# Rebuilding the second mixer of a two-layer decoder kernel: ordered blocks, heads in pairs on both partition halves

## The chip, the cores and the metric

The kernel runs on one core of one Trainium2 chip. The metric is device microseconds of one execution. A core has TensorE (PE in the profile, its weight loads are PEld), VectorE (DVE), ScalarE (ACT), GpSimd (POOL) and SyncE (SP), which here issues every DMA.

## The reference, cut to what matters

256 tokens of width 1024 pass two layers, each a mixer and then a mixture of experts. The second mixer is sparse attention with 16 query heads in 4 groups; three branches share the queries, and their outputs are weighted by gates:

```python
kv = einsum('bsd,de->bse', rmsnorm(x_mid, kv_norm), kv_w)      # 6 parts of 4 groups x 64
k_cmp, v_cmp = compress(kv[0]), compress(kv[1])                # 15 blocks; silu(blk @ w1) @ w2
q = partial_rope((h @ w_q)[..., :1024]); gates = sigmoid((h @ w_q)[..., 1024:])
o_c = softmax(q @ k_cmp * scale, masked) @ v_cmp               # and the same for
o_s, o_w = ...                                                 # selected and window keys
out = (gates[0] * o_c + gates[1] * o_s + gates[2] * o_w) @ w_out
h = h + hier_moe(rmsnorm(h))                                   # 32 experts, 2 of one group per token
```

With 256 tokens every causal key block is selected and the window covers all, so both remaining branches are causal attention over all tokens, each with its own keys and values.

## The kernel before

Every instruction is placed by hand: one program per engine, with semaphore counts between them. **Weights** come through a ring of 6 slots of 2 MB; load n goes to slot n % 6, and SP issues it once the counter `used` says that load n - 6 has been read. `SPLIT` lists the loads of the mixers. Each is multiplied as three fp32r products (high part times high part, and the two cross terms): `hi_quarter` (L430, ACT) copies a quarter of a load to the one buffer `hi_N`, `lo_quarter` (L443, DVE) subtracts it in place, and `rows` (L1529, PE) runs 8 steps k of 6 matmuls of 512 columns (L1541), one pair of steps per quarter. `rows` calls `between(k)` ahead of step k, so that other PE work can stand inside a block.

**The experts** (`moe`, L1695 on PE) run in 8 steps of 4 experts, 12 MB each: gates, ups, downs. The first two steps are special: of step 0 the downs, and of step 1 the ups, don't lie in the ring but in spare places (`spare`, `spare_down`, `spare_up`) that are filled in `load_moe` (L497) by `spare_start` (L511) and `spare_rest` (L521), which SP reaches in its program order, between the gate loads of step 1 and its downs. In layer 1 `spare_all` (4 MB) is issued in `spare_rest`, behind the second gate load of step 1, which waits for the last output projection.

**The second mixer** on PE (L1873 to L2009): transposes of h (L1471); block 8 (compressed keys and values, load 52); KVc transposes (L1880); block 9 with the compression matmuls (L1893, 64 by 64 tiles, load 53) inside its steps 0 to 3; its second product (L1903); block 10; gate products (L1914); blocks 11 and 12 (queries, loads 56 and 57). After them, one after the other: 24 transposes of keys and queries (L1935), copied by both engines into `QT`, which holds each head on 64 partitions and zeros (GpSimd memsets, L631 to L635) on the other 64; the scores against the compressed keys (L1958, head by head); their softmax on DVE (L1394 to L1404); 32 transposes of it (L1968) and 8 copies of 15 partitions (L1436).

Then the **head loop** over 32 steps u (16 heads for tokens 0 to 127 with 128 keys, 16 heads for tokens 128 to 255 with 256 keys), in three stages on four engines:

```python
for u in range(T * NH):                  # PE
    if u and u + 2 < T * NH:
        scores(u + 2)                    # L1951 per branch, mask L1952
    if u >= 3 and u % 2:
        outputs(u // 2 - 1)              # a pair of heads: L1989, L1995
    turned(u)                            # transposes L1978
```

DVE runs `normalise(u)` (L1419 to L1422), then `maxima(u + 2)` (L1412); ACT runs `exps(u + 2)` (L842), then the copy `evac(u)` (L850). After it come the output projections `rows(13)` and `last_rows(14)` (L1508) with the router inside, and `moe(1)`.

## Time and profile before

| | us |
|---|---|
| three runs: median (lowest, highest) | 786.35 (784.41, 787.15) |
| the profiled execution: its time, and its span | 785.64, 783.7 |

| engine | busy us (share of the span) |
|---|---|
| PE | 653.1 (83%) |
| PEld | 446.6 (57%) |
| DVE | 295.2 (38%) |
| ACT | 197.8 (25%) |
| POOL | 12.9 (2%) |

The page cuts the span into 40 slices of 19.6 us; a digit is the busy share of a slice in tenths. The experts of layer 0 fill slices 7 to 17, the second mixer slices 18 to 27, the experts of layer 1 the rest. DMA moves 239.19 MB in all.

### The profile page before, as it was taken

How to read it: one execution, taken by the hardware profiler on the slowest of the kernel's cores; microseconds unless marked ns; L12 is line 12 of the kernel's file. 1: busy time of each engine (PE TensorE's matmuls, PEld its weight loads, DVE VectorE, ACT ScalarE, POOL GpSimd, SP SyncE). 2: the span in 40 equal slices, each digit the busy share in tenths (PEclk: the TensorE clock that was granted, in tenths of full speed). 3: DMA queues.
4: the chain of work that ended last, by engine and by line, in shares of the span. 5: the costliest groups of instructions: out<-in, count | busy, mean ns of one | idle time of the engine just before them, and what ended most of it. 6: DMA issues, size and time to landing. Idle time of an engine off the chain costs nothing.

```text
span 783.7 us, 12526 instructions
## 1 busy us (share of the span) xinstructions
PE 653.1 (83%) x5224; PEld 446.6 (57%) x5224; DVE 295.2 (38%) x703; ACT 197.8 (25%) x459; POOL 12.9 (2%) x15
## 2 busy tenths in 40 slices
PE   7999999999758668677899889989999787685773
PEld 6977886655335235226688777768555453352431
DVE  4573475422120120126385368774632211201103
ACT  5344551211010010006153237772111100100101
POOL 0000000000000000000000300000000000000000
PEclk9999999999898899898899879999999998988978
DMA  9968278698999999999755500012899999999993
GB/s 323 388 177 341 108 274 354 261 420 342 420 418 415 421 417 413 421 368 319 263 215 183 194 0 2 1 55 107 340 412 367 420 414 421 417 414 422 415 405 141
DMA packets 65316, 239.19 MB, mean 305 GB/s; under 512 B 14056, under 2 KB 14192, under 8 KB 48880
## 3 DMA queue, kind: packets, MB, share of 16 engines
q1 hardware_dynamic: 65264, 238.45, 77.9%
q8 instruction: 38, 0.62, 0.3%
q14 instruction: 14, 0.11, 0.0%
HBM read 237.40 MB, written 1.05 MB: 304 GB/s over the span
## 4 chain that ended last, share of the span: by engine, by line
PE 40%; issue 30%; DMA 18%; SPq 7%; DVE 4%; ACT 1%; DVEq 0%; POOLq 0%; POOL 0%; ACTq 0%
PE bank L1541 14%; DMA ring<-in_moe_w_gate 14%; PE bank L1774 5%; DMA ring<-in_moe_w_down 3%; PE bank L1508 3%; PE bank L1951 3%; SPq L587 3%; SPq L495 3%; PE bank L1978 2%; PE bank L1717 1%; PE bank L1958 1%; PE bank L1995 1%; PE bank L1893 1%; PE bank L1818 1%; PE bank L1641 1%
## 5 line engine op out<-in xcount | busy, mean ns | idle before, releaser
L1774 PE MATMUL bank<-ring,xT 128*32 128x256 f32 x1920 | 131.4, 434 | 53.1 <-DMA ring<-in_moe_w_gate 52.1
L1774 PEld LDWEIGHTS bank<-ring,xT 128*32 128x32 f32 x1920 | 72.4, 124 | 113.1 <-issue 84.9
L1125 DVE TENSOR_TENSOR xT<-bank,gains 128x512 f32<-128x512 f32 x16 | 11.1, 691 | 196.3 <-PE bank L1717 196.3
L1818 PE MATMUL bank<-ring,area 128*32 128x512 f32 x384 | 50.4, 671 | 19.5 <-DMA ring<-in_moe_w_down 17.2
L1717 PEld LDWEIGHTS bank<-area,h 128*128 128x128 f32 x512 | 59.4, 192 | 8.4 <-issue 6.6
L763 ACT ACTIVATE xT<-bank,gains 128x128 f32<-128x128 f32 x64 | 18.3, 369 | 173.4 <-PE bank L1717 173.4
L1717 PE MATMUL bank<-area,h 128*128 128x128 f32 x512 | 60.2, 276 | 0.1
L1541 PE MATMUL bank<-ring_r,xs_wide 128*128 128x512 f32 x144 | 57.4, 399 | 0.0
L1729 PE MATMUL bank<-area 128*128 128x512 f32 x112 | 51.8, 605 | 0.0
L447 DVE TENSOR_TENSOR ring_r<-ring,hi_A 128x1024 fp32r<-128x1024 f32 x32 | 38.8, 1222 | 30.6 <-ACT hi_A L441 30.6
L441 ACT ACTIVATE hi_A<-ring 128x1024 fp32r<-128x1024 f32 x32 | 33.7, 1056 | 39.9 <-PE bank L1541 23.4
L1818 PEld LDWEIGHTS bank<-ring,area 128*32 128x32 f32 x384 | 14.7, 120 | 47.0 <-issue 45.6
L1177 DVE TENSOR_TENSOR area<-bank,area 128x256 f32<-128x256 f32 x16 | 6.8, 424 | 89.8 <-ACT area L771 89.8
L447 DVE TENSOR_TENSOR ring_r<-ring,hi_N 128x1024 fp32r<-128x1024 f32 x28 | 33.7, 1219 | 18.2 <-ACT hi_N L441 18.2
L441 ACT ACTIVATE hi_N<-ring 128x1024 fp32r<-128x1024 f32 x28 | 29.1, 1053 | 27.5 <-PE bank L1541 23.7
L1729 PEld LDWEIGHTS bank<-area 128*128 128x128 f32 x112 | 20.1, 189 | 25.9 <-issue 25.9
L1541 PE MATMUL bank<-hi_A,xs_wide 128*128 128x512 f32 x80 | 32.1, 401 | 0.0
L777 ACT ACTIVATE area<-bank 128x512 f32<-128x512 f32 x16 | 9.6, 598 | 88.6 <-PE bank L1818 74.4
L1951 PE MATMUL bank<-area 128*128 128x128 f32 (+1 forms) x128 | 31.7, 359 | 0.0
L1541 PE MATMUL bank<-hi_A,x_lo_A 128*128 128x512 f32 x80 | 31.2, 390 | 0.0
L842 ACT ACTIVATE area<-bank,nmax 128x128 f32<-128x128 f32 (+1 forms) x64 | 26.4, 417 | 18.9 <-DVE nmax L1412 18.6
L1541 PEld LDWEIGHTS bank<-ring_r,xs_wide 128*128 128x128 f32 x144 | 28.0, 194 | 5.3
(277 smaller groups left out, 1008.0 us busy)
## 6 DMA issues: line engine op xcount, KB each, us to landing
ring<-in_moe_w_gate SPq DMA_DIRECT2D x32, 2048.0 KB, 18.8
ring<-in_moe_w_up SPq DMA_DIRECT2D x28, 2048.0 KB, 18.4
ring<-in_moe_w_down SPq DMA_DIRECT2D x28, 2048.0 KB, 20.5
ring<-in_mlstm_w_in SPq DMA_DIRECT2D x5, 2048.0 KB, 20.4
ring<-in_kv_w SPq DMA_DIRECT2D x3, 2048.0 KB, 14.5
ring<-in_mlstm_w_out SPq DMA_DIRECT2D x2, 2048.0 KB, 13.1
area<-in_moe_w_down SPq DMA_DIRECT2D x2, 2048.0 KB, 13.1
area<-in_moe_w_up SPq DMA_DIRECT2D x2, 2048.0 KB, 17.6
```

Source lines behind the costliest of these rows:

```text
L441: act.activation(hi_of(i)[0][:, ks, :], columns(n)[:, ks, :], ACT.Copy).then_inc(hi_ready, 1)
L447: dve.tensor_tensor(hi_of(i)[1][:, ks, :], columns(n)[:, ks, :], hi_of(i)[0][:, ks, :], ALU.subtract).then_inc(parts_ready, 1)
L495: sp.dma_start(columns(n), src).then_inc(load_in[n % RING], 16)
L587: sp.dma_start(dst, src).then_inc(small_in, 16)
L842: act.activation(PN[:, u % NBUF, b * n:(b + 1) * n], bank[S_BANK[u % NBUF]][:, b * n:(b + 1) * n], ACT.Exp, bias=nmax[:, u % NBUF, b:b + 1 ...
L1508: ins = mm(bank[b + t][:, :], xp[:, k, at], w[:, k, :], start=(k == 0 and m == 0), stop=(k == KT - 1 and m == 2))
L1541: ins = mm(bank[b + t][:, :], xp[:, k, at], w[:, k, :], start=(k == 0 and m == 0), stop=(k == KT - 1 and m == 2))
L1717: ins = mm(bank[5 + k // 4][:, k % 4 * P:(k % 4 + 1) * P], h[:, t, k, :], Sel[:, j % 2, t, :], start=(t == 0), stop=(t == T - 1))
L1729: ins = mm(bank[2 * t + b][:, :], GT[:, j % 2, t * P:(t + 1) * P], Y[:, j % 2, b * 512:(b + 1) * 512], start=start, stop=stop)
L1774: ins = mm(bank[4][r * WIN:(r + 1) * WIN, m * F:(m + 1) * F], xwin[:, j % 2, k, r * WIN:(r + 1) * WIN], w[r][:, k, :], start=(k == 0), sto ...
L1818: ins = mm(bank[5 + b][r * WIN:(r + 1) * WIN, :], hidT[:, f, r * WIN:(r + 1) * WIN], w[r][:, f, b * 512:(b + 1) * 512], start=(f == 0), st ...
L1951: mm(s_bank[:, b * n:(b + 1) * n], q_of(hd, t), KTn[:, b, hd // (2 * HG), 0:n], start=True, stop=True)
```

## The change

The change renumbers the mixer's loads and reorders its blocks: compressed keys and values (52), queries (53), compression weights (54), queries (55), keys of both branches (56), values of both branches (57). All PE work that stood between the blocks and the head loop moves into the steps of the blocks: gate products, KVc transposes, compression, `turn_queries`, the scores against compressed keys, key transposes and the transposes of the compressed softmax. That softmax is done for all heads at once, in rows of 32 columns per head, so 8 transposes of 128 by 128 stand for 32 small ones; the compressed values are made 4 times, at 4 partition offsets. `QT` holds two heads, one on each partition half, with no zeros.

The head loop runs over 16 pairs w. `scores` makes both branches of one head in one matmul of 64 partitions and 2n columns, and the second head's on the other 64 partitions into another bank; the masks are one matmul per head over both branches. `maxima` is one reduction for both heads and branches. DVE keeps `normalise(w)`, then `maxima(w + 2)`, with 4 scalings per pair; ACT keeps `exps(w + 2)`, then two copies. The score banks are double buffered by pairs (before: three banks by heads), the transposed products `PTn` by pairs, and each head of a pair has one bank for its transposes.

The start of the mixer: the transposes of token tile 0 may begin one addition earlier, but a quarter of x is complete only after tile 1; ACT makes the high part of x straight from the banks. In both expert layers the downs of step 1 (before: its ups) lie in the spare places, and in layer 1 `spare_all` is issued ahead of the head loop's end instead of behind the second gate load. The output projection's high parts get a place of their own (`hi_out`). The diff, cut to its core:

```diff
+L_KV0, L_CMP, L_KV1, L_Q, L_NOUT = 52, 54, 56, (53, 55), 58
+PAIRS = NH // 2
...
         def in_spare(j, m, first):
 
-            return first and (j == 0 and m >= 4 or j == 1 and m in (2, 3))
+            return first and m >= 4
...
-            if first and j == 0:
-                return L_MOE[layer] + m
             if first:
-                return L_MOE[layer] + 4 + m - 2 * (m > 3)
+                return L_MOE[layer] + 4 * j + m
             return L_MOE[layer] + LOADS * j + m - N_SPARE
...
                     sp.dma_start(pair_down_of(spare[0]), downs(0, 2)).then_inc(spare_in, 16)
-                    sp.dma_start(spare[1].rearrange("p (r c) -> p r c", r=2), ups(GROUP, 2)).then_inc(spare_up_in, 16)
+                    sp.dma_start(pair_down_of(spare[1]), downs(GROUP, 2)).then_inc(spare2_in, 16)
...
-                    sp.wait_ge(*((spare_used, 4) if layer else (hsT_done, 4)))
-                    sp.dma_start(spare_down[1].rearrange("p (r f d) -> p r f d", r=1, f=FT), downs(3, 1)).then_inc(spare_in, 16)
                     if layer:
-                        sp.wait_ge(oN_done, T * NH // 2)
-                        sp.dma_start(spare_up[1].rearrange("p (r c) -> p r c", r=1), ups(GROUP + 3, 1)).then_inc(spare_up_in, 16)
+                        spare_all()
+                    else:
+                        spare_fourth(hsT_done)
+                    if layer:
+                        sp.wait_ge(oN_done, T * PAIRS)
+                        sp.dma_start(spare2_down[1].rearrange("p (r f d) -> p r f d", r=1, f=FT), downs(GROUP + 3, 1)).then_inc(spare2_in, 16)
                     else:
                         spare_all()
...
-                    if layer:
-                        spare_all()
                     sp.dma_start(spare_down[0].rearrange("p (r f d) -> p r f d", r=1, f=FT), downs(2, 1)).then_inc(spare_in, 16)
...
+                if layer:
+                    spare_fourth(spare_used)
...
+            load(L_Q[0], w_nq[:, :, 0:LC])
...
+            load(L_Q[1], w_nq[:, :, LC:2 * LC])
+            keys_values = w_kv[:, :, LC:3 * LC].rearrange("p k (b u n) -> p k b u n", b=2, u=2)
...
+                sp.dma_start(columns(n).rearrange("p k (b n) -> p k b n", b=2), keys_values[:, :, :, u, :]).then_inc(load_in[n % RING], 16)
...
-            pool.memset(vcn[:, :, :], 0.0).then_inc(cpad_ready, 1)
...
-            pool.wait_ge(rstd_ready, 3)
-            pool.wait_ge(used, 2 * (L_Q + 2))
-            pool.memset(QT[DH:P, :, 0, :, :], 0.0).then_inc(qpad_ready, 1)
-            pool.wait_ge(qpad_ready, 1)
-            pool.memset(QT[0:DH, :, 1, :, :], 0.0).then_inc(qpad_ready, 1)
-            pool.wait_ge(qpad_ready, 2)
-            pool.memset(PcT[:, :, :], 0.0).then_inc(cpad_ready, 1)
-            pool.wait_ge(cpad_ready, 2)
+            pool.wait_ge(used, 2 * (L_CMP + 1))
+            pool.memset(vcn[:, :, :, :], 0.0).then_inc(cpad_ready, 1)
+            pool.wait_ge(used, 2 * (L_Q[1] + 1))
+            pool.memset(Pc[:, :, :, :], 0.0).then_inc(cpad_ready, 1)
...
+            def split_kv(q):
+
+                act.wait_ge(xt_done, 4 + q + 1)
+                for k in (2 * q, 2 * q + 1):
+                    ins = act.activation(x_hi[X_KV][:, k, :], bank[q][:, k % 2 * S:(k % 2 + 1) * S], ACT.Copy, scale=gains[:, G_KV, k:k + 1])
+                ins.then_inc(xh_ready, 1)
...
+            act.wait_ge(spare_used, 4)
+            act.wait_ge(spare2_used, 4)
+            hi_quarter(act, 8, 0)
+            hi_quarter(act, 8, 1)
+            split_kv(0)
+            hi_quarter(act, 8, 2)
+            split_kv(1)
+            hi_quarter(act, 8, 3)
+            split_kv(2)
+            split_kv(3)
             squares(2, places(12288, 12800, 13312, 13824))
+            x_quarters(act, X_Q, xT[1], False, lambda q: (xt_ready, 4 + q + 1))
             hi_all(9)
-            act.wait_ge(c1_ready, 2)
-            act.activation(c1e[:, :], c1[:, :], ACT.Exp, scale=-1.0).then_inc(c1_exp, 1)
-            hi_all(10)
-            act.wait_ge(used, 2 * (L_CMP + 1))
-            x_quarters(act, X_Q, xT[1], False, lambda q: (xt_ready, 8 + q + 1))
-            hi_all(11)
             act.wait_ge(ngate_done, 1)
             act.wait_ge(scale_ready, 2)
...
+            hi_all(10)
+            queries(0)
+            act.wait_ge(c1_ready, 2)
+            act.activation(c1e[:, :], c1[:, :], ACT.Exp, scale=-1.0).then_inc(c1_exp, 1)
+            hi_all(11)
+            queries(1)
+            evac_turned(0)
+            evac_turned(1)
+            hi_quarter(act, 12, 0)
+            hi_quarter(act, 12, 1)
+            evac_turned(2)
+            evac_turned(3)
+            hi_quarter(act, 12, 2)
+            hi_quarter(act, 12, 3)
+            act.wait_ge(sc_ready, 1)
...
+            evac_turned(4)
+            evac_turned(5)
+            act.wait_ge(used, 2 * (L_KV1 + 1) + 2)
...
+            def exps(w):
+
+                n = P * (w // PAIRS + 1)
+                act.wait_ge(mN_ready, w + 1)
+                if w >= NBUF:
+                    act.wait_ge(ptN_done, 2 * (w - NBUF + 1))
+                for r in range(2):
+                    for b in range(2):
+                        c = 2 * r + b
+                        act.activation(PN[:, w % NBUF, c * n:(c + 1) * n], bank[w % 2 * 2 + r][:, b * n:(b + 1) * n], ACT.Exp,
+                                       bias=nmax[:, w % NBUF, c:c + 1], accum_out=lsum[:, w % NBUF, c:c + 1]).then_inc(eN_ready, 1)
+
+            def evac(w):
+
+                n = 2 * P * (w // PAIRS + 1)
+                for r in range(2):
+                    act.wait_ge(ptN_done, 2 * w + r + 1)
+                    if w >= 2:
+                        act.wait_ge(oN_done, w - 1)
+                    act.activation(PTn[:, w % 2, r, 0:n], bank[6 + r][:, 0:n], ACT.Copy).then_inc(ptN_a, 1)
...
+            for w in range(T * PAIRS):
+                if w + 2 < T * PAIRS:
+                    exps(w + 2)
+                evac(w)
+
+            hi_quarter(act, 13, 0)
+            hi_quarter(act, 13, 1)
+            act.wait_ge(oN_done, T * PAIRS)
...
+            for t in range(T):
+                pe.wait_ge(h_ready, 7 + t)
+                for b in range(4):
+                    if b == 3:
+                        pe.wait_ge(h_ready, 8)
+                    for k in (2 * b, 2 * b + 1):
+                        ins = nc.tensor.transpose(bank[b][:, (k % 2) * S + t * P:(k % 2) * S + (t + 1) * P], h[:, t, k, :], ident)
+                    if t:
+                        ins.then_inc(xt_done, 1)
             rows(8, X_KV, 4)
...
+            def beside_q0(k):
+
+                if k == 1:
+                    pe.wait_ge(xt_ready, 8)
...
+                if k == 2:
+                    pe.wait_ge(projN_read, 2)
...
+                if k == 4:
+                    pe.wait_ge(cT_ready, 3)
+                    pe.wait_ge(ngate_exp, 2)
+                    arrived(pe, L_CMP)
+                if 4 <= k < 7:
+                    compress(k - 4)
+
+            def beside_q1(k):
+
+                if k == 0:
+                    compress(3)
+                if k == 3:
+                    pe.wait_ge(c1s_ready, 1)
+                    for g in range(NG):
...
+                    for j in range(HG):
+                        for g in range(NG):
+                            ins = mm(bank[1][j * WIN:j * WIN + NCMP, g * DH:(g + 1) * DH], c1s[DH:P, g * NCMP:(g + 1) * NCMP], w_cmp2[DH:P, :],
+                                     start=True, stop=True)
+                    ins.then_inc(c2_done, 1)
+                if k == 6:
+                    pe.wait_ge(c2_ready, 1)
+                    for a in range(2):
...
+            def beside_keys(k):
+
+                if k == 1:
+                    pe.wait_ge(c2_ready, 2)
+                    pe.wait_ge(projN_read, 4)
+                    turn_queries(0)
+                if k == 4:
+                    pe.wait_ge(kcT_ready, 1)
+                    pe.wait_ge(projN_read, 6)
+                    turn_queries(1)
+
+            def beside_values(k):
+
+                if k < 4:
+                    t, a = k // 2, k % 2
+                    pe.wait_ge(qkT_a, 4)
+                    for j in range(HG):
+                        for r in range(2):
+                            at = slice(r * DH, (r + 1) * DH)
+                            col = ((t * 2 + a) * HG + j) * 16
+                            ins = mm(bank[1 + r][:, col:col + NCMP], QT[at, a, j, t * P:(t + 1) * P], kcT[at, a, :], start=True, stop=True)
...
+                if k == 5:
+                    pe.wait_ge(projN_read, 8)
+                    for b in range(2):
+                        for a in range(2):
+                            for t in range(T):
+                                ins = nc.tensor.transpose(bank[(3, 0)[b]][:, a * S + t * P:a * S + (t + 1) * P], Kn[:, t, b, a * P:(a + 1) * P], ident)
...
+                if k == 7:
+                    pe.wait_ge(pc_ready, 1)
+                    for t in range(T):
+                        for g in range(NG):
+                            ins = nc.tensor.transpose(bank[6 + t][:, g * P:(g + 1) * P],
+                                                      Pc[:, t, HG * g:HG * (g + 1), :].rearrange("p h n -> p (h n)"), ident)
...
+            rows(9, X_Q, 6, between=beside_q0)
+            rows(10, X_Q, 4, lambda t: pe.wait_ge(projN_read, t + 1), beside_q1)
+            rows(11, X_KV, 6, lambda t: pe.wait_ge(q_ready, t + 1), beside_keys)
+            rows(12, X_KV, 4, lambda t: pe.wait_ge(q_ready, t + 3), beside_values)
+            pe.wait_ge(qkT_a, 6)
...
+                if w >= 2:
+                    pe.wait_ge(eN_ready, 4 * (w - 1))
+                for r in range(2):
+                    at = slice(r * DH, (r + 1) * DH)
+                    mm(bank[w % 2 * 2 + r][:, 0:2 * n].rearrange("p (b n) -> p b n", b=2), QT[at, a, j, t * P:(t + 1) * P], KTn[at, :, a, 0:n],
+                       start=True, stop=True)
+                for r in range(2):
+                    ins = mm(bank[w % 2 * 2 + r][:, 0:2 * n].rearrange("p (b n) -> p b n", b=2)[:, :, t * P:n], ident_b[:, :],
+                             mask_qb[:, :].rearrange("p (o n) -> p o n", o=1).to_broadcast([P, 2, P]), start=False, stop=True,
                              skip_group_check=True)
...
+            pe.wait_ge(sc_ready, 1)
+            scores(0)
+            scores(1)
+            for w in range(T * PAIRS):
+                if w + 2 < T * PAIRS:
+                    scores(w + 2)
+                turned(w)
+                if w:
+                    outputs(w - 1)
+            outputs(T * PAIRS - 1)
```

## Rows read from the trace of the kernel before

**Rows 1.** The page's slices: busy share of DMA, in tenths

```profile
DMA  9968278698999999999755500012899999999993
```

**Rows 2.** Busy time by stretch: length, engines (instructions), granted PE clock, DMA share, GB/s

```profile
180.00:184.00 4.00, 4.00 (x64) 1.93 (x60) 2.14 (x6) 0.60 (x1) 0.00 (x0) 1.00 0.31 80
602.00:606.00 4.00, 4.00 (x68) 2.08 (x64) 1.74 (x6) 0.60 (x1) 0.00 (x0) 1.00 0.61 170
360.40:436.70 76.30, 72.55 (x431) 59.53 (x431) 45.27 (x87) 28.26 (x42) 0.70 (x1) 0.95 0.65 238
436.70:465.50 28.80, 24.04 (x138) 20.96 (x137) 16.44 (x42) 6.71 (x19) 7.11 (x3) 0.70 0.29 110
465.50:520.00 54.50, 53.54 (x506) 42.76 (x506) 41.67 (x157) 40.29 (x152) 0.00 (x0) 1.00 0.01 2
550.80:569.90 19.10, 17.77 (x142) 11.43 (x143) 13.34 (x59) 2.17 (x8) 0.70 (x1) 1.00 0.98 386
```

**Rows 3.** The chain of waits from the last projection to the output projection: start, us, what

```profile
414.77 21.88 PE bank L1541 x96
...
443.58 4.08 PE bank L1958 x32
...
449.02 6.76 PE bank L1958 x32
...
465.53 0.42 PE bank L1978 x2
...
523.96 12.79 PE bank L1541 x48
```

**Rows 4.** The chain of waits inside the head loop

```profile
468.91 0.37 PE bank L1989 x4
...
471.53 0.37 PE bank L1989 x4
...
498.04 0.37 PE bank L1989 x4
498.41 0.87 PE bank L1995 x16
499.28 0.59 PE bank L1978 x4
499.87 0.43 PE bank L1951 x2
500.36 0.49 PE bank L1951 x2
...
502.38 0.37 PE bank L1989 x4
```

**Rows 5.** Timeline of PE: start, us, line, shape, count, idle time before and its releaser

```profile
356.79 3.67 PE L1471 MATMUL bank<-const,h 128*128 128x128 f32 x16 [4.84 <-issue]
...
382.11 2.26 PE L1893 MATMUL bank<-area,ring 64*64 64x75 f32 x32
384.30 0.51 PE L1541 MATMUL bank<-hi_N,xs_wide 128*128 128x512 f32 x1
...
411.00 3.77 PE L1914 MATMUL bank<-w_ngate,xT 128*128 128x48 f32 x32
```

**Rows 6.** The same timeline in the experts of layer 1

```profile
583.23 3.64 PE L1774 MATMUL bank<-ring,xT 128*32 128x256 f32 x64
```

**Rows 7.** Groups by line and shape, 462 to 530 us: busy us, mean ns

```profile
L842 ACT ACTIVATE area<-bank,nmax 128x256 f32<-128x256 f32 x32 | 14.9, 470 | 9.0 <-DVE nmax L1412 8.9
...
L1412 DVE TENSOR_REDUCE nmax<-bank 128x2 f32<-128x512 f32 x16 | 11.0, 687 | 7.1 <-PE bank L1952 7.1
...
L1422 DVE TENSOR_SCALAR area<-area,ncoef 128x256 f32<-128x256 f32 x32 | 9.9, 350 | 0.6
L850 ACT ACTIVATE area<-bank 128x512 f32<-128x512 f32 x16 | 9.5, 596 | 1.7 <-PE bank L1978 1.4
```

**Rows 8.** Timeline of the DMA queue: start, us, line, what

```profile
569.86 0.92 SPq L550 DMA_DIRECT2D ring<-in_moe_w_down  x2
```

More of the change, by code:

```diff
@@ L1407, in maxima @@
[L1407 to L1423 removed]
+            lo_quarter(dve, 11, 3)
```

495 lines of the change are left out of this document (213 added, 282 removed).

## The prediction

> **What bounds the kernel now.** I read the slices first, then the stretches, then the chain of waits. The DMA digits are 9 in both expert layers and fall to 0 to 2 in slices 23 to 27 [rows 1]: the experts are paced by their 96 MB each, the second mixer is not, because its weights have landed and the ring waits to be read. So a microsecond saved in the mixer starts the last 200 us of transfers a microsecond earlier, and what PE or DVE do inside the experts hardly counts.
>
> The mixer has three stretches [rows 2]. In the first (360.4 to 436.7) the five blocks run with PE busy 72.55 of 76.30 us. In the second (436.7 to 465.5, 28.8 us) the small steps follow one another; the clock is 0.70 on average, and the scores against the compressed keys alone take 4.08 and 6.76 us [rows 3]. In the third, the head loop, PE is busy 53.54 of 54.50 us while DVE and ACT have 41.67 and 40.29: PE sets the pace. The reader is to see one stretch that need not be there and one that PE fills.
>
> **Part 1: the small steps move into the blocks.** The whole of 28.8 us goes away as a stretch of its own, and its PE work comes back inside the first stretch, where the clock is high. Sum of what comes back:
> - 32 transposes (16 of queries, 8 of keys, 8 of the softmax). Four transposes take 0.59 us [rows 4], so 0.148 each: 4.7 us. The 24 small softmax transposes and the 8 copies are gone.
> - 32 products against compressed keys, 64 records. At the high clock a 128-column weight load sets the pace of such narrow products: 32 gate records take 3.77 us [rows 5], 0.118 each: 7.6 us. This halves to 3.8 if two partition halves overlap; I take the high end, nearest to the row.
> - Entering another tile shape costs something: the first four records of the outputs take 0.37 us where later ones go at 0.87 / 16 = 0.054 us, 0.22 for four [rows 4], so 0.15. Ten new insertions, in and out: some 2 us.
> - 12 more matmuls of the second compression product, 24 records at 0.054: 1.3 us.
>
> Together 15.6 us. The Trainium skill (TensorEngine Tiling (Array Packing), Key Properties) says that a change of tiling mode drains TensorE, which speaks against scattering 64-partition products between full ones. The row agrees, at 0.15 us, and that price is in the sum; by the rule alone I would have to guess the drain.
>
> Then the pipe must fill before the first turned pair: scores 1.2, maximum 0.7, four exponentials 1.5, normalisation 0.85, together 4.2 us (before, the first two heads' exponentials were already made). At the start, the first quarter of x is whole after 10 of 16 transposes instead of 4. They take 3.67 us [rows 5], so 1.4 later, less the DVE copy that falls away: 0.7 us. The earlier permission for tile 0 is worth nothing: PE was idle for 4.84 us for no semaphore [rows 5], so the additions were not last.
>
> Against that, the blocks lose less. 240 matmuls at 21.88 / 96 = 0.228 us [rows 3] are 54.7 us, four compressions at 384.30 - 382.11 = 2.19 [rows 5] 8.8, gates 3.7, the rest about 2: 69 of 76.3 us. The other 7 are waits for VectorE and slow matmuls after them. The new order puts a block of queries, whose x is ready, right behind block 8, and the gates before its first late need. But it also makes new waits: DVE waits for the gate exponentials ahead of the cT copies, PE waits at step 7 for the softmax, behind both key evacuations on DVE. I count 5 of the 7 as still lost, 2 regained; bounds are 0 regained and all 7.
>
> Sum: -28.8 + 15.6 + 4.2 + 0.7 - 2.0 = **-10.3 us**.
>
> GpSimd's memsets of `vcn` and `Pc` wait for loads, with only the next `rms` queued behind them, which is due 100 us later: nothing. The key and value loads come in shorter runs, and the output weights in 64-partition pieces; DMA is busy 0.65 of the first stretch [rows 2] and is needed last at 524 us [rows 3]: nothing.
>
> **Part 2: the head loop.** A pair in the second half takes 502.38 - 498.04 = 4.34 us, in the first half 471.53 - 468.91 = 2.62 [rows 4]. PE's items of the long pair: transposes 1.18, outputs 0.37 + 0.87 = 1.24, scores the rest, 1.92. The new scores stream 512 columns: two records of 256 take 0.43 us [rows 4], so 0.86 for a head, and if the two partition halves run at once, 0.86 for both; masks 0.21, entry and exit 0.3: 1.37. PE's sum is 3.8 us.
>
> No run of before has two row tiles alone; this is the unknown. For overlap: the experts' four column tiles run 64 records of 256 columns in 3.64 us [rows 6], 0.057 each against 0.215 alone. Against: the compressions on 64 by 64 tiles take 0.068 us for 75 columns [rows 5], which is what they take one at a time. I lean to the first. The skill's same page says that row tiles are independent and speed up by up to 2 if they write different banks, which these do.
>
> The other bound is the loop through the tight buffers. From the end of one pair's exponentials: two copies 1.2 (0.596 each), transposes of the second head 0.6, outputs 1.24, scores 1.37 and their drain 0.2, maximum over 1024 columns 1.2 (0.687 for 512), four exponentials 1.8 (0.470 each, overlapping), hand-offs 0.2 [rows 4, 7]: 7.8 us for two pairs, 3.9 each. VectorE needs 1.2 + 4 x 0.27 + 0.4 = 2.7, ACT 3.0. So 3.9 against 4.34, over some 7 pairs: **-3.1 us**. For the short pairs the same sum gives 2.6 to 2.7 against 2.62: nothing.
>
> **Part 3: transfers.** In both expert layers the queue runs dry once, while step 1's downs hold two slots: 4 us at 0.31 and 4 us at 0.61 [rows 2], 2.8 and 1.6 us idle. With ups in the slots they come free 6 us earlier, and both gaps close: **-4.4 us**.
>
> Moving 4 MB ahead looks like 10 us more, and isn't. Before, the queue holds 8 MB at 550.8 and has moved 386 GB/s x 19.1 us = 7.4 MB when step 0 frees the next slots at 569.86 [rows 2, 8]; 1 MB, 2.4 us, is left. After, 4 MB are gone in 10 us and the queue stands idle until the router is done; the gain is that rest less a restart, 0.7 us (between 0 and 2.4): **-0.7 us**.
>
> Total: -10.3 - 3.1 - 4.4 - 0.7 = -18.5 us on the profiled execution's 785.64 (span 783.7): 767.1. That execution lies 0.7 below the median of 786.35, so the forecast is **767.8 us**.
>
> **Rivals.**
> 1. Row tiles don't overlap. Each pair pays its second head's stream, 0.86 us over 8 long pairs and 0.43 over 8 short ones: +10.3 us, 778 us. For it stand the compressions of rows 5, against it rows 6. Chance 0.22.
> 2. The blocks fit perfectly and row tiles overlap even in the narrow products: another -5 and -3.8 us, 759 us. The 0.95 clock of the blocks speaks for a little of it. Chance 0.1.
> 3. Slower: the head loop's clock falls. It holds 8 x (3.8 + 2.4) = 50 us of PE work, and each microsecond of it costs another one at 1.2 GHz. The granted clock fell to 0.70 in the stretch of small steps after PE had waited [rows 2], and the new loop has hand-offs in every pair. From 18.5 us of work at the lower level on, two fifths of the loop, the gain is gone; with half, 792 us. Against it: the loop before, at 98% busy, held 1.00, and the new one leaves PE idle for a tenth of a microsecond at a time. Chance 0.05.
> 4. It doesn't do what it says: DVE's order stalls PE in every block and the loop keeps 4.3 us; parts 1 and 2 give 0 to -6, 776 to 785 us. Chance 0.08.
>
> The forecast (763 to 773) has 0.55. **Range:** 759 to 780, which leaves out rival 3, most of 4 and a little below. Faster by over 0.3% (about what a measurement can tell from no change): 0.93; within: 0.03; slower: 0.04.
>
> **What would show it.** Right: the wait between the last block and the first turned pair is near 4 us; the first stretch grows to 90 us or so at a clock near 1; long pairs at 3.9 us; no dips of DMA in the second expert step, but DMA idle for some 9 us while the router of layer 1 works. Wrong: scores at 2.2 us a pair (rival 1); PE idle before L1541 in blocks 9 to 12 for a VectorE subtraction (rival 4); a loop clock below 0.9 (rival 3).

## The result, and the profile after

The changed kernel takes **756.29 us** (median of 4 runs, 755.62 to 757.07) against 786.45 for the kernel before (4 runs on the same chip, 784.41 to 787.15): ratio 0.962, 95% interval 0.960 to 0.964. In a later series (run e15 below) it took 758.04 beside 784.16, ratio 0.9655 (0.9626 to 0.9684). The forecast was 767.8, with a range from 759 to 780; the time lies below the range. The sign was right, the size was not: 18.5 us were forecast and some 26 to 30 came.

The page of the kernel after, busy shares and one row of the slices (in tenths):

```profile
PE 631.5 (84%) x5128; PEld 417.3 (55%) x5128; DVE 279.4 (37%) x634; ACT 197.3 (26%) x465; POOL 7.9 (1%) x13
...
DMA  9969349699999999999959553015599999999992
```

Against [rows 1], the 8 of slice 9 (the dip at 180 us; the first slice is slice 0) is a 9. Slices 20 to 27 read 59553015 where they read 55500012: 4 MB are sent at the head loop's start. A slice is a fortieth of a shorter span, so the digits are for orientation only. The stretches, as in [rows 2]:

```profile
core 0: us, PE busy (x) PEld busy (x) DVE busy (x) ACT busy (x) POOL busy (x), PEclk, DMA share, GB/s
180.00:184.00 4.00, 4.00 (x60) 1.82 (x56) 2.14 (x6) 0.60 (x1) 0.00 (x0) 1.00 1.00 400
360.25:441.89 81.64, 81.64 (x549) 66.77 (x549) 49.30 (x99) 33.19 (x54) 3.19 (x3) 0.98 0.72 219
441.89:446.44 4.55, 3.18 (x21) 1.38 (x20) 3.35 (x10) 3.91 (x18) 0.00 (x0) 1.00 0.77 252
446.44:498.82 52.38, 45.23 (x431) 29.09 (x429) 37.74 (x112) 40.52 (x150) 0.00 (x0) 1.00 0.26 102
535.00:540.00 5.00, 4.93 (x46) 4.07 (x48) 3.36 (x13) 1.45 (x6) 0.00 (x0) 1.00 0.10 40
540.00:545.00 5.00, 5.00 (x78) 3.59 (x67) 1.63 (x6) 0.00 (x0) 0.00 (x0) 1.00 0.23 33
```

The stretch of small steps (28.8 us at a clock of 0.70) is gone. The five blocks are PE work from end to end, 81.64 of 81.64 us. The head loop is shorter than before, and PE no longer fills it: 45.23 of 52.38 us, while before it was 53.54 of 54.50. So something else sets its pace. DMA is all but idle for ten microseconds while the router works.

Five points divide both traces: the first matmul of block 8 (A), the first transpose of a normalised pair (B), the first matmul of the output projection (C), GpSimd's norm of layer 1 (D), and the end of the span. Differences of starts, in us:

```
stretch        before   after   change   forecast
start to A     360.42   360.25   -0.2    -2.8 + 0.7 = -2.1
A to B         105.11    85.94  -19.2    -28.8 + 15.6 + 4.2 - 2.0 = -11.0
B to C          58.43    52.63   -5.8    -3.1
C to D          29.48    27.79   -1.7    0
D to the end   230.3    228.2    -2.1    -1.6 - 0.7 = -2.3
sum                             -28.9    -18.5
```

These stretches are sharper than the times. Between runs of kernels that are the same up to A, A moves by over 3 us, with the transfers and the clock at the end of the first expert layer. Where nothing is edited, the stretches behind it repeat within 0.5 us, but for what the clock does: C to D takes 27.8 or 29.4 (below), and a head loop that opens at the lower clock is longer. That happened in two traces. In e14, the second trace of the kernel before, B to C took 59.7 us instead of 58.4 (clock 0.70 from 465 to 470 us, against 1.00), and in e8, a relative of the changed kernel, 54.4 instead of 52.6. So the head loop gained 5.8 us by the table and 7.1 by the other trace of before. The experiments are read by stretch, and by their time where a difference is large.

In block 12 the timeline of PE (start, us, line, shape, count) shows what a small step costs between full matmuls:

```profile
423.94 0.39 PE L1603 MATMUL banks<-hi_N,x_lo_kv 128*128 128x512 f32 x1
424.26 1.07 PE L2025 MATMUL banks<-kcT,xT 64*128 64x15 f32 x16
425.26 0.50 PE L1603 MATMUL banks<-hi_N,xs_wide 128*128 128x512 f32 x1
425.59 0.40 PE L1603 MATMUL banks<-ring_r,xs_wide 128*128 128x512 f32 x1
...
435.62 0.39 PE L1603 MATMUL banks<-hi_N,x_lo_kv 128*128 128x512 f32 x1
435.85 1.03 PE L2033 MATMUL banks<-const,area 128*128 128x128 f32 x8
436.64 0.48 PE L1603 MATMUL banks<-hi_N,xs_wide 128*128 128x512 f32 x1
436.96 0.40 PE L1603 MATMUL banks<-ring_r,xs_wide 128*128 128x512 f32 x1
```

Projection matmuls start every 0.227 us. From 423.94 to 425.59 they lose 1.65 - 2 x 0.227 = 1.2 us to 16 records against the compressed keys; from 435.62 to 436.96 they lose 0.88 us to 8 transposes. On the way into the 64-partition shape 0.09 us go (424.26 - 423.94 - 0.227). Behind the group the first projection matmul costs 0.10 to 0.11 more than its pace; behind the transposes, which change no tile shape, it is 0.09, so little of that is the shape's.

The head loop, in the chain of waits (start, us, what), where [rows 4] stood before:

```profile
472.54 1.12 PE banks L2075 x8
473.65 0.37 PE banks L2087 x4
474.02 0.87 PE banks L2093 x16
474.89 1.06 PE banks L2057 x4
475.95 0.34 PE banks L2060 x2
...
476.31 1.24 DVE nmax L1475
...
478.40 1.11 ACT area L879 x5
479.51 0.50 ACT area L889
...
480.14 1.11 PE banks L2075 x8
```

Two pairs take 480.14 - 472.54 = 7.60 us: transposes, outputs, scores, maximum, exponentials, one copy, transposes. That is the chain through the buffers for which the forecast had 7.8. Scores of both heads (L2057) take 1.06 us.

### The profile page after: what moved, and what is told of

Same layout as the page of the kernel before. It is cut to its first block, busy times and chain, and to the rows that moved or that the text cites. A ratio compares the mean times of both kernels' runs of the same rounds, so it can differ in the third digit from the quotient of the medians.

```text
span 754.8 us, 12246 instructions
## 1 busy us (share of the span) xinstructions
PE 631.5 (84%) x5128; PEld 417.3 (55%) x5128; DVE 279.4 (37%) x634; ACT 197.3 (26%) x465; POOL 7.9 (1%) x13
## 4 chain that ended last, share of the span: by engine, by line
PE 45%; issue 31%; DMA 16%; DVE 4%; ACT 2%; SPq 1%; DVEq 0%; POOLq 0%; POOL 0%; ACTq 0%
PE banks L1603 17%; DMA ring<-in_moe_w_down 15%; PE banks L1872 4%; PE banks L1648 3%; PE banks L1570 3%; PE banks L1828 3%; PE banks L1779 2%; ACT area L879 1%; PE banks L1944 1%; DVE nmax L1475 1%; PE banks L2075 1%; PE banks L1791 1%; PE banks L2057 1%; DMA ring<-in_mlstm_w_in 1%; PE banks L1703 1%
## 5 line engine op out<-in xcount | busy, mean ns | idle before, releaser
L1828 PE MATMUL banks<-ring,xT 128*32 128x256 f32 x2048 | 133.1, 418 | 42.1 <-DMA ring<-in_moe_w_gate 40.5
L1828 PEld LDWEIGHTS banks<-ring,xT 128*32 128x32 f32 x2048 | 73.5, 120 | 102.1 <-issue 69.8
L1872 PE MATMUL banks<-ring,area 128*32 128x512 f32 x320 | 47.6, 749 | 23.1 <-DMA ring<-in_moe_w_down 21.6
L1779 PEld LDWEIGHTS banks<-area,h 128*128 128x128 f32 x512 | 59.4, 192 | 8.4 <-issue 6.6
L1779 PE MATMUL banks<-area,h 128*128 128x128 f32 x512 | 60.2, 276 | 0.1
L1603 PE MATMUL banks<-ring_r,xs_wide 128*128 128x512 f32 x144 | 56.9, 395 | 0.0
L1791 PE MATMUL banks<-area 128*128 128x512 f32 x112 | 51.8, 605 | 0.0
L1603 PE MATMUL banks<-hi_A,xs_wide 128*128 128x512 f32 x80 | 32.1, 401 | 0.0
L1603 PE MATMUL banks<-hi_A,x_lo_A 128*128 128x512 f32 x80 | 31.2, 391 | 0.0
L1603 PEld LDWEIGHTS banks<-ring_r,xs_wide 128*128 128x128 f32 x144 | 27.5, 191 | 5.2
## 6 DMA issues: line engine op xcount, KB each, us to landing
ring<-in_moe_w_gate SPq DMA_DIRECT2D x32, 2048.0 KB, 18.5
```

The lines of the kernel that those rows point to most:

```text
L1603: ins = mm(bank[b + t][:, :], xp[:, k, at], w[:, k, :], start=(k == 0 and m == 0), stop=(k == KT - 1 and m == 2))
L1779: ins = mm(bank[5 + k // 4][:, k % 4 * P:(k % 4 + 1) * P], h[:, t, k, :], Sel[:, j % 2, t, :], start=(t == 0), stop=(t == T - 1))
L1791: ins = mm(bank[2 * t + b][:, :], GT[:, j % 2, t * P:(t + 1) * P], Y[:, j % 2, b * 512:(b + 1) * 512], start=start, stop=stop)
L1828: ins = mm(bank[4][r * WIN:(r + 1) * WIN, m * F:(m + 1) * F], xwin[:, j % 2, k, r * WIN:(r + 1) * WIN], w[r][:, k, :], start=(k == 0), sto ...
L1872: ins = mm(bank[5 + b][r * WIN:(r + 1) * WIN, :], hidT[:, f, r * WIN:(r + 1) * WIN], w[r][:, f, b * 512:(b + 1) * 512], start=(f == 0), st ...
```

## The experiments

Each is the kernel after with one edit, unless it says otherwise. "Its stretch" is compared with the table above.

### In the blocks

**e1: the steps of block 12 behind it.**

```diff
                     if layer:
+                        sp.wait_ge(qkT_done, 6)
                         spare_all()
...
-            rows(12, X_KV, 4, lambda t: pe.wait_ge(q_ready, t + 3), beside_values)
+            rows(12, X_KV, 4, lambda t: pe.wait_ge(q_ready, t + 3))
+            for k in range(KT):
+                beside_values(k)
```

> The changed kernel with the steps that stood between the k steps of block 12 (compressed-key scores, key transposes, softmax transposes) put behind block 12 instead; the 4 MB that go ahead wait for the key transposes. Theory A (the old stretch of small steps was long because its engines waited for one another, so hiding them behind a block removes their waits too): PE loses nothing by moving its 5.9 us, but 5.4 us of VectorE and ScalarE steps and the fall of the clock come into the open: +4 to +9 us on 756.3, PE idle over 5 us between block 12 and the first turned pair, clock of that stretch below 0.85. Rival B (the gain of the first part lies in cheaper operations, not in the place where they stand): within 2 us of 756.3.

Measured: 762.54 us (761.26 to 765.41), +6.3; A to B 91.5 us, +5.6. The stretch behind the blocks:

```profile
436.50 4.39 PE L2026 MATMUL banks<-kcT,xT 64*128 64x15 f32 x64
440.82 1.97 PE L2034 MATMUL banks<-const,area 128*128 128x128 f32 x8
446.50 1.97 PE L2040 MATMUL banks<-const,area 128*128 128x128 f32 x8 [3.71 <-DVE area L1463]
...
452.30 0.70 PE L2060 MATMUL banks<-area,xT 64*128 64x256 f32 x4 [1.37 <-ACT area L880]
```

PE waits 3.71 us for VectorE's softmax, and the transposes take 1.97 us instead of 1.03; the granted clock of 436.5 to 453.3 is 0.70, as in the old stretch. Theory A stands: the place is worth 5.6 us for this part alone, waits and clock together.

**e2: narrow products on one partition half.** For `at = slice(r * DH, (r + 1) * DH)` in `beside_values` stands `at = slice(0, DH)`.

> The changed kernel with the products of both heads against the compressed keys on partitions 0 to 63 (the second head's scores are then the first head's, so the output is another one). Theory A (two row tiles run at once, which is why 16 records took 1.00 us, 0.0625 each, where the forecast had 0.118): the four groups take 1.9 us each and the time rises by 3.6 us to 760. Rival B (a record of 15 columns takes 0.0625 us wherever it stands): four groups of 1.0 us, no change.

Measured: 760.99 us (757.41 to 761.68), +4.7; blocks 84.57 us from A to their last start against 81.25, +3.3. The first group of 16:

```profile
424.51 1.95 PE L2025 MATMUL banks<-kcT,xT 64*128 64x15 f32 x16
```

1.95 instead of 1.07 us: the forecast's 0.118 us a record holds for one row tile, and two run at once. The weight loads of the group are busy for 1.86 of the 1.95 us here, and for 0.97 of the 1.07 in the changed kernel.

**e3: compression early.** In `beside_q0` gates and KVc's transposes move from k = 1 and 2 to k = 0, the compression from k = 4 to k = 1.

> The changed kernel with gates, the transposes of KVc and the first compression moved from k steps 1, 2 and 4 of block 9 to 0, 0 and 1, so that PE reaches the compression as it did before the change: right behind VectorE's copies. Theory A (the stall of before, 1.59 + 2.16 us of idle PE and then matmuls at the lower clock, was a matter of the order alone, and the new order regained all of it): +3 to +6 us, with PE idle before the transposes and before the first compression. Rival B (VectorE is far enough ahead by now that the order does not matter): within 1 us of 756.3.

Measured: 757.53 us (755.87 to 758.62); blocks 81.55 us. PE idles 1.14 us before the gates and 0.58 before the compression. The first of the two isn't new: where block 8 runs at the full clock from its start, as it did here, the changed kernel waits behind that block too, as in e11:

```profile
371.68 0.47 PE L1603 MATMUL banks<-hi_N,x_hi_q 128*128 128x512 f32 x1 [1.22 <-DVE ring_r L444]
```

(in the first trace of the changed kernel a slower start of block 8 covered it). Against the 81.0 us that the blocks take in the traces with such a start (e5, e6, e11, e13, e15), the order on PE is worth 0.5 to 0.6 us: rival B, for this edit alone.

**e12: e3, and VectorE's splitting of block 9's weights behind its copies of cT**, as it stood before the change. The gates and the transposes of KVc move once more, from inside the block to ahead of it:

```diff
-            for q in range(3):
-                lo_quarter(dve, 9, q)
...
-            lo_quarter(dve, 9, 3)
...
                 dve.tensor_copy(cT[:, NG, 0:CB], bank[2][:, 0:CB]).then_inc(cT_ready, 1)
+            lo_all(9)
             lo_all(10)
...
-            rows(9, X_Q, 6, between=beside_q0)
+            beside_q0(0)
+            rows(9, X_Q, 6, between=lambda k: k and beside_q0(k))
```

> The kernel of run e3 with VectorE's splitting of block 9's weights moved behind its copies of cT, as it stood before the change; gates and transposes of KVc stand ahead of the block. Theory A (of the 5 us that the blocks lost before, the order on PE was worth the 2.1 us of e3 and VectorE's order the rest: PE waits for the copies and then for the first quarter of the weights): the stretch of blocks loses 4 to 6 us against the changed kernel, with the first matmuls behind the wait at the lower clock; 760 to 762 us. Rival B (e3 already shows all that the order is worth, and the rest of the old loss lay in VectorE's heavier copies of x): 757 to 758.

Measured: 757.62 us (756.91 to 761.44); blocks 83.57 us, +2.5 against those with a start at the full clock (81.0), +2.0 against e3.

```profile
374.03 0.24 PE L1964 MATMUL banks<-const,pe_in 32*128 32x32 f32 x1
377.46 0.47 PE L1601 MATMUL banks<-hi_N,x_hi_q 128*128 128x512 f32 x1 [3.19 <-DVE ring_r L444]
```

The old stall is back, with its releaser: PE idles for 3.19 us for the first quarter of split weights, and most of the matmuls behind it start 0.38 to 0.43 us apart. Counted between projection matmuls, wait and slow start take 4.1 us here, where the changed kernel loses 1.4 at the same wait. So the orders of the two engines are worth 2.5 us together, and VectorE's, with the gates ahead, 2.0 of them; the blocks of before lost 5.2 and regained 3.7 (below). The forecast had taken this wait for lasting. Theory A holds in kind, at 2.5 us for 4 to 6; the time alone would not show it, and what the other 1.2 us hang on was not tried.

### In the head loop

**e4: both heads' scores on one partition half.** In `scores`, `at = slice(0, DH)` for both.

> The changed kernel with the scores of both heads of a pair on partitions 0 to 63 (the second head's scores are the first head's, another output). Theory A (row tiles overlap in the loop, 1.06 us of scores for a long pair and 0.63 for a short one): scores take 1.9 and 1.05 us, PE's sum of a long pair goes from 3.5 to 4.35 and takes the pace over from the chain through the buffers (3.8): +0.55 for 8 long pairs and +0.3 for 8 short ones, +7 us in all, 763. Rival B (they do not overlap, and the pace is that of the chain through the buffers): scores stay at 1.06 us and the time at 756.

Measured: 764.89 us (761.28 to 771.65), +8.6, but with times 10 us apart, so the stretch is the better measure: from the first outputs to C 54.54 us instead of 49.20, +5.3. In the chain:

```profile
477.13 1.91 PE banks L2057 x4
479.04 0.33 PE banks L2060 x2
```

1.91 us for scores instead of 1.06, and a long pair takes 4.35 us, PE's sum with no wait in it: rival 1 of the forecast falls, two row tiles do overlap, by a factor of 1.8. It costs less than twice 0.85 for every two long pairs because PE had 0.6 us of slack in them.

**e5: the copies ahead of the exponentials on ScalarE.**

```diff
             for w in range(T * PAIRS):
+                evac(w)
                 if w + 2 < T * PAIRS:
                     exps(w + 2)
-                evac(w)
```

> The changed kernel with ScalarE's order in the head loop turned round: the two copies of pair w first, then the four exponentials of pair w + 2. Theory A (the pace of long pairs, 4.10 and 3.50 us in turn, is set by the chain through the tight buffers, in which the copies stand behind the exponentials): with the copies first the exponentials wait for the transposes of a pair, which stand behind the scores on PE, and the chain gets longer by about a copy and a row of transposes where it can't be hidden: +3 to +8 us, long pairs at 4.2 to 4.8 us. Rival B (the order of ScalarE doesn't matter, since it is busy 40.5 of 52.4 us): within 1 us of 756.3; it may even take away the 0.36 us for which PE waits for a copy in every second pair, -2 us.

Measured: **749.62 us** (749.25 to 751.01), ratio 0.9525 (0.946 to 0.959), 6.7 us less than the changed kernel. Both theories had it otherwise: A the sign, B the size. The chain has only PE in it now:

```profile
473.23 1.06 PE banks L2057 x4
474.29 0.33 PE banks L2060 x2
474.61 0.87 PE banks L2075 x8
475.49 0.37 PE banks L2087 x4
475.86 0.87 PE banks L2093 x16
476.73 1.06 PE banks L2057 x4
```

Each long pair takes 3.50 us and each short one 2.20 (4.10 and 3.50 in turn, and 2.45 and 2.69 before the edit); from the first outputs to C 43.86 us instead of 49.20. The timeline says why. ScalarE's rows here:

```profile
471.59 1.08 ACT L889 ACTIVATE area<-banks 128x512 f32<-128x512 f32 x2 [0.60 <-PE banks L2075]
472.56 0.48 ACT L879 ACTIVATE area<-banks,nmax 128x256 f32<-128x256 f32 x1
```

and in the changed kernel:

```profile
476.12 1.04 PE L2075 MATMUL banks<-const,area 128*128 128x128 f32 x8
...
477.57 0.47 ACT L879 ACTIVATE area<-banks,nmax 128x256 f32<-128x256 f32 x1 [1.63 <-DVE nmax L1475]
...
479.39 1.10 ACT L889 ACTIVATE area<-banks 128x512 f32<-128x512 f32 x2
...
480.14 1.11 PE L2075 MATMUL banks<-const,area 128*128 128x128 f32 x8 [0.36 <-ACT area L889]
```

Behind the scores of pair w + 2 two things start at once: PE turns pair w (0.87 us) and VectorE takes the maximum (1.23 us). The copies need the former, the exponentials the latter, so the copies can go first. In the changed order ScalarE idles 1.63 us for the maximum, though the first head lies turned after about half of PE's row at 476.12 and the pair at 477.16, and then the copies wait out four exponentials as well.

**e6: the second head's copy on VectorE**, behind the maxima, the first one still on ScalarE behind the exponentials.

> The changed kernel with the copy of the second head's turned pair moved from ScalarE to VectorE (behind the maxima of pair w + 2). PE's work is the same, ScalarE loses 0.55 us a long pair and VectorE gains about 0.68. Theory A (the chain exponentials, copies, transposes sets 3.8 us a long pair and PE alone could do 3.50): long pairs at 3.5 to 3.6 us, 2 to 3 us less in all, 753.5. Rival B (PE sets the pace; what the trace calls a wait for a copy is only a hand-off): no change. Rival C (VectorE's order delays the maxima): slower by 1 to 3 us.

Measured: 756.69 us (755.96 to 757.43), loop 49.19 us: nothing. The row says what is left:

```profile
480.81 1.06 PE L2085 MATMUL banks<-const,area 128*128 128x128 f32 x8 [0.40 <-ACT area L889]
```

PE waits for the first head's copy, which stands where it stood. ScalarE's load was not the matter, the place of the copy in its order was. The verdict "PE sets the pace" (rival B of this run) would have been the wrong lesson from the same number, as e5 shows.

### At the start of block 8, and the transfers

**e7: transposes of h in the order of x's quarters** (for b, then for t, instead of for t, then for b).

> The changed kernel with the 16 transposes of h ahead of block 8 in the order of the quarters of x (both tiles of two slices of k, then the next two) instead of one tile after the other, so that the first quarter is whole after 4 of 16. Theory A (the forecast's 0.7 us for the later start of block 8 is real: 10 of 16 transposes instead of 4): 1.0 to 1.4 us less between the first transpose and the first matmul of the block (4.24 us now), and as much off the whole. Rival B (the start of block 8 hangs on VectorE's and ScalarE's splitting of the weights, which goes on meanwhile): less than 0.4 us.

Measured: 754.59 us (753.56 to 757.57); from the first transpose to A 3.33 us instead of 4.24. Theory A, at 0.9 us.

**e8, e13: up weights in the second spare place again**, in both layers (e8) and in layer 0 alone (e13), beside e15, the changed kernel once more. The edit puts back the old `in_spare`, `moe_load`, `gates_used` and `down_used` and the loads and matmuls that go with them.

> The changed kernel with the old choice of what lies in the second spare place: the up weights of step 1 of each expert layer instead of its down weights; the mixer and the 4 MB sent ahead stay as they are. Theory A (the forecast's part 3: both dips of DMA come back and each delays the end of its layer by what it loses, 2.8 and 1.6 us): +4.4 us, 760.7. Rival B (the first layer's dip is hidden, since its last transfers have landed before PE is through with the steps in hand, at a lower clock; only the second counts): +1.5 to +2.5 us.

> The changed kernel with the up weights of step 1 in the second spare place in layer 0 alone (layer 1 keeps the new choice). Theory A (forecast: the dip costs what DMA loses in it, 2.8 us, since the whole layer is paced by transfers): 2.8 us more than the changed kernel run beside it. Rival B (about half of it is hidden, since in the changed kernel the last downs that come earlier find PE at the lower clock): 0.8 to 1.8 us more.

> The changed kernel, once more, beside e13. Its stretches (blocks with fill 85.9 us, head loop 52.6, layer 1 from the norm on 228.2) are expected within 0.4 us of the first profile, the time at 756 us.

Measured: e8 761.64 us (760.02 to 764.59), D to the end 230.6 us, +2.4; the dip of layer 1 is back, deeper than before the change (0.35 of 4 us, where [rows 2] has 0.61). Its +5.3 by the time is no proof of theory A's 4.4: its profiled run holds 1.8 us of a head loop that opened at the lower clock (0.66 over its first 10 us), 0.8 of a slow start of block 8 and 1.6 of the long form of C to D. e13 758.57 (757.08 to 759.97) beside e15 with 758.04 (756.76 to 758.78): +0.5, D to the end 227.9 in the one and 228.3 in the other. With six runs of each, spread over 2 to 3 us, +0.5 excludes the 2.8 of theory A, but neither nothing nor the 1.4 us that the traces show below. So the dip of layer 1 costs about what DMA loses in it (2.6 us of transfers for 2.4), and that of layer 0, which is back (0.39 of 4 us at 180 us in e13), some 0.5 to 1.4 us instead of 2.8.

**e14: the kernel before again**, for its trace.

> The kernel before, once more, for a second profile. If the start of block 8 is at 360.4 us in every run of it, 0.2 us is the gain of part 3 in layer 0; if it varies like in the changed kernel's relatives (358.5 to 361.8), one pair of profiles can't tell, and this one may lie between 360 and 363 us. The other stretches are expected within 0.3 us of the first profile, but for the output projection, which took 12.79 us or 11.16 us as the clock was lower or full at its start.

Measured: 786.56 us; A at 360.24, B to C 59.7, D to the end 230.3. How layer 0 ends in e14:

```profile
341.61 1.92 PE L1809 MATMUL bank<-ring,area 128*32 128x512 f32 x16 [0.47 <-ACT area L773]
...
356.61 3.68 PE L1471 MATMUL bank<-const,h 128*128 128x128 f32 x16 [5.20 <-issue]
```

and in e15 and e12:

```profile
339.70 3.58 PE L1863 MATMUL banks<-ring,area 128*32 128x512 f32 x16 [1.86 <-DMA ring<-in_moe_w_down]
...
356.39 3.67 PE L1933 MATMUL banks<-const,h 128*128 128x128 f32 x16 [5.70 <-issue]
```

```profile
339.05 1.92 PE L1861 MATMUL banks<-ring,area 128*32 128x512 f32 x16 [1.47 <-DMA ring<-in_moe_w_down]
```

The sixteen records of this line take 1.92 us at the full clock; in e15 they take 3.58, at a granted clock of 0.66 (339 to 344 us). All 17 traces sort by when this group starts and how long it takes. With the old choice (4 traces) the transposes of h begin at 356.6 to 357.4, mean 357.0. With the new one, the transfer that this group waits for comes early (the group starts at 338.7 to 339.9) in 11 of 13; in 3 of these the group runs at the full clock and the transposes begin at 354.4 on average, 2.6 us sooner, as forecast; in 8 it runs at the lower clock and they begin at 355.7, 1.3 sooner; in 2 (e1, e6) the transfers are as late as before and nothing is gained. What decides the clock, the wait ahead of it doesn't show: 1.47 to 1.86 us in the slow ones, 1.47 to 1.87 in the others. That stays open.

**e11: the 4 MB of layer 1 at their old place in SyncE's order.**

> The changed kernel with the 4 MB of the second layer's spare places (two pairs of down weights) sent at the old point of SyncE's order, behind the first gate and up weights, instead of in the head loop. Theory A (the forecast's sum: the queue stands idle while the router works in either case, so 4 MB ahead are worth one rest of 1 MB less a restart): +0.7 us, bounds 0 and 2.4, and the idle 9 us of DMA around 540 us gone. Rival B (the queue would be filled longer now that the mixer is 27 us shorter and the ring has the same room): the whole 10 us count, +5 us or more.

Measured: 758.26 us (756.66 to 759.74); D to the end 229.1, +0.9, and no hole of DMA at 540 us. The forecast's 0.7 holds. C to D took 29.4 us in this run, where the output projection ran at

```profile
500.00:510.00 10.00, 10.00 (x41) 8.12 (x40) 6.32 (x7) 3.18 (x3) 0.00 (x0) 0.90 0.00 0
```

a clock of 0.90. It did so in four of fifteen traces of the changed kernel and its relatives (e2, e8, e11, e15) and in both of the kernel before, so the 1.7 us of C to D in the table can't be put to an edit.

### Two edits together, and a third

**e9** is e5 and e7 together, **e10** adds the scores of the first two pairs to k step 6 of block 12, with the first pair's maximum, exponentials and normalisation ahead of the values' evacuation:

```diff
+                if k == 6:
+                    pe.wait_ge(qkT_a, 6)
+                    pe.wait_ge(sc_ready, 1)
+                    scores(0)
+                    scores(1)
                 if k == 7:
                     pe.wait_ge(pc_ready, 1)
```

> Copies before the exponentials (749.6 alone) and the transposes of h in the order of x's quarters (754.6 alone), together. Theory A (the one acts in the head loop, the other at the start of block 8, and both lie on PE's path): the gains of 6.7 and 1.7 us add up to 748. Rival B (the earlier start is given back at a wait later in the mixer or in the experts): 749.5.

> The kernel of the run before with the scores of the first two pairs moved from behind block 12 into its k step 6, the maximum and the first pair's exponentials and normalisation ahead of the evacuation of the values. Theory A (the 4.5 us from the end of block 12 to the first turned pair is the fill of the pipe, which nothing covers; its 1.9 us of scores are PE work in either place): what is left behind the block is the copy of the softmax (1.1 us, it needs the place of the block's x), so 2.5 to 3.5 us less, 745. Rival B (VectorE's steps, now ahead of the block's end, were hidden by the fill and delay the softmax transposes instead): less than 1 us.

Measured: e9 750.10 us (748.1 to 751.86, 6 runs), no better than e5 by its time. By stretch, from the first transpose of h to C, it takes 135.7 us against 136.9 in e5: the 0.9 to 1.2 us are there, and the start of block 8 differed. e10 **746.82 us** (745.78 to 748.95, 6 runs), ratio 0.9507 (0.947 to 0.954): about 9 to 11 us less than the changed kernel, the best of all. From the last projection to the first outputs it takes 4.65 us instead of 7.82, but the blocks take 1.9 more, since the scores are PE's work in either place. I had expected 2.5 to 3.5 and not taken that off; 1.3 is left.

## Why the prediction missed

**Part 1, -11.0 forecast, -19.2 measured.** The stretch of 28.8 us went, and the fill came at 4.3 for 4.2. The first stretch, though, was to grow to 90 us or so, and it is 81.6. Two steps failed, and both are terms of the sum.
- *What comes back, 15.6 us:* it is 9.0. The compressed-key scores cost 4 x 1.2 = 4.8 instead of 7.6 and their share of the switches, 8.4 in all: "I take the high end, nearest to the row", and the row had one tile shape on all partitions. e2 shows that the low end was right. The Trainium skill (TensorEngine Tiling (Array Packing), Key Properties) says that tiles work in parallel and that a change of mode drains the engine. e2 and e4 agree with the first; of the second the rows of block 12 show 0.09 us on the way in, and on the way out hardly more than behind transposes of the full shape. The 32 transposes cost 4 x 0.88 = 3.5 instead of 5.5 with their switches: four at a time, as in [rows 4], have entry and exit in their 0.59 us, which I paid for once more. The second compression product cost 0.7 for 1.3.
- *"5 of the 7 as still lost, 2 regained":* the blocks of before lost 5.2 us in one place, behind block 8. Its timeline has 7.64 us between two projection matmuls (371.68 and 379.32) with 3.65 us of work in them, and 1.2 us more in slow matmuls after:

```profile
371.68 0.39 PE L1541 MATMUL bank<-hi_N,x_lo_kv 128*128 128x512 f32 x1
373.67 1.07 PE L1880 MATMUL bank<-const,area 128*128 128x128 f32 x8 [1.59 <-DVE area L1301]
...
377.07 2.32 PE L1893 MATMUL bank<-area,ring 64*64 64x75 f32 x32 [2.16 <-DVE ring_r L447]
379.32 0.79 PE L1541 MATMUL bank<-hi_N,xs_wide 128*128 128x512 f32 x1
```

In the changed kernel, about 1.5 us of such loss are left, either as that wait of 1.2 us or as a slow start of block 8 that hides it; net 3.7 us are regained. The new waits that I feared didn't come. e12 shows what the second of these waits hung on: VectorE's copies standing ahead of the weights of the next block. With e3's order on PE that is 2.5 of the 3.7; the rest was not tried. I had named an order, of queries behind block 8, and then not followed which VectorE instruction ends the wait.

Together 6.6 + 1.7 us, which is the 8.2 of the table but for 0.1.

**Part 2, -3.1 forecast, -5.8 measured.** The mechanism was right: row tiles overlap (e4), and the chain through the buffers sets the pace, 7.6 us for 7.8. What was mis-sized: a long pair is 3.80 on average, not 3.9, and I counted 7 of 8, together 4.3 for 3.1; short pairs take 2.57 (0.4 us in all, forecast nothing); the rest, 1.1, lies at the ends of the loop and where short pairs give way to long ones, which the sum left out. By the other trace of before, e14, the stretch gained 7.1, since its loop opened at the lower clock. PE's sum was put at 3.8 and is 3.50, so the two bounds were 0.3 apart, not 0.1, as the text had them, and the gap between them was there to be taken: e5 takes it.

**Part 3, -4.4 - 0.7 forecast, some -3 measured.** Layer 1 came as forecast, 2.1 for 2.3; its two terms don't add up as the forecast had them, though, since taken back one at a time they cost 2.4 (e8, for 1.6) and 0.9 (e11, for 0.7). Layer 0 is the step that failed in the other direction: 1.4 us on the average of 13 traces for 2.8, and 0.5 by the times of e13 and e15. The last transfer landed 2.6 us sooner in 11 of 13 traces (344.5 us on average for 347.2) and not sooner in two, but in 8 of the 11 PE did the work on the transfers at the lower clock.

**The start, +0.7:** 4.24 from the first transpose to A against 3.63 before, +0.6, and e7 takes it away again. **Rivals:** 1 falls (e4). 3 falls for the time (clock 1.00 in the loop), but e8 shows its mechanism in small, at 1.8 us. 4 falls: of the waits for a VectorE subtraction one is there, 1.2 us ahead of block 9, and no more. Rival 2 had two halves. "Row tiles overlap even in the narrow products" came true, at 3.6 us for 3.8. "The blocks fit perfectly" did not: beyond the forecast they regained 1.7 us, for 5. That its 759 us lie nearest to the measured time is in part luck, since the cheaper transposes, the ends of the loop and C to D made up for what was missing. The price for overlap stood in the trace of before, at another tile shape (the four column tiles of [rows 6]), and the forecast used it for the head loop and not here.

## What to carry to other kernels

When small steps move into a stretch that PE fills, ask of each wait there which instruction on which queue ends it, and whether that queue's new order still has it in front; a count of microseconds lost is no reason that they stay lost. Where two engines start at once behind the same step, a third that serves both should take first what is ready first: two lines exchanged were worth 6.7 us here, and moving half of the work to an idler engine was worth nothing. And a transfer that ends sooner is worth only what the engine waiting for it doesn't lose to its own clock.

## What the runs showed that I had not expected

- Two row tiles of 64 x 128 overlap at 512 columns (1.06 against 1.91 us for two heads' scores) and at 15 columns, where the weight loads are busy for nine tenths of the time (1.07 against 1.95 us for 16 records).
- A full-size transpose costs 0.11 us in a row of eight. Going into another tile shape costs 0.09 us; the first projection matmul behind an inserted group is 0.09 to 0.11 us late whether the shape changed or not.
- After equal waits of 1.5 to 1.9 us for the same transfer, the same group of products runs at the lower clock in 8 traces and at the full one in 3, with all that follows 1.3 us later or sooner.
- Before the transposes of h PE stands idle for 4.8 to 5.7 us in all 17 traces, for no semaphore that the profile shows, behind the end of the expert layer. What it does there was not tried.
